# PSUM pairs assigned by kind in one attention loop of a two-block kernel

**Profiler page.** The page is one execution under the profiler, slowest core; times in us unless marked ns, Lnnn a source line. Parts: engine busy times, 40 slices in busy tenths (PEclk is TensorE's granted clock), DMA queues, the critical chain, the costliest instruction groups (busy, mean ns, idle before and its releaser), DMA issues.

```text
span 3002.5 us, 23370 instructions
## 1 busy us (share of the span) xinstructions
PE 2639.8 (88%) x8074; PEld 1387.7 (46%) x8074; DVE 1573.3 (52%) x3510; ACT 651.6 (22%) x1573; POOL 547.8 (18%) x523
## 2 busy tenths in 40 slices
PE   8998999999998999999999988889877777777776
PEld 3684446666444444356657533445432323232222
DVE  1106335443106991266634676647675676758554
ACT  2114220001001002156511112212121221222111
POOL 0000000000000000000001343334434434434332
PEclk9997899999999999999999998999999899999999
DMA  3220023343221221000236999999999999999997
GB/s 137 99 84 1 22 84 140 140 168 128 90 77 64 84 79 49 14 1 1 81 117 253 380 377 384 398 392 411 411 419 404 387 420 420 420 420 420 420 420 313
DMA packets 87156, 685.25 MB, mean 228 GB/s; under 512 B 9960, under 2 KB 10600, under 8 KB 12800
## 3 DMA queue, kind: packets, MB, share of 16 engines
q0 software_dynamic: 73728, 536.90, 44.0%
q1 hardware_dynamic: 11264, 141.82, 12.4%
q10 hardware_dynamic: 2048, 5.03, 0.5%
HBM read 681.62 MB, written 2.10 MB: 228 GB/s over the span
## 4 chain that ended last, share of the span: by engine, by line
PE 64%; DMA 23%; DVE 8%; ACT 3%; issue 1%; POOL 0%; ACTq 0%; DVEq 0%
PE psum L345 34%; DMA weights<-in_experts,expert 12%; PE psum L896 12%; DMA slot<-in_experts,expert 11%; PE psum L829 3%; PE psum L738 3%; PE psum L683 2%; PE psum L796 2%; DVE slot L1835 2%; PE psum L760 1%; DVE weights L1835 1%; PE psum L811 1%; PE psum L746 1%; ACT spare_row L1292 1%; PE psum L519 1%
## 5 line engine op out<-in xcount | busy, mean ns | idle before, releaser
L896 PE MATMUL psum<-slot,spare_row 128*128 128x512 f32 x1096 | 518.6, 618 | 123.0 <-ACT spare_row L1292 120.6
L896 PE MATMUL psum<-weights,spare_row 128*128 128x512 f32 x952 | 457.2, 625 | 152.4 <-ACT spare_row L1292 145.8
L1835 DVE CUSTOM_DVE_ANT_0 slot<-slot,hT 128x1024 f32<-128x1024 f32 x274 | 333.6, 1222 | 198.2 <-DMA slot<-in_experts,expert 196.6
L345 PE MATMUL psum<-xnT,weights 128*128 128x257 f32 (+2 forms) x1568 | 423.8, 432 | 2.8 <-DVE xnT L1341 2.8
L896 PEld LDWEIGHTS psum<-slot,spare_row 128*128 128x128 f32 x1096 | 207.0, 196 | 410.9 <-issue 211.9
L1889 POOL DMA_INDIRECT weights<-in_experts,expert x238 | 253.2, 1064 | 767.6 <-PE psum L896 399.2
L1835 DVE CUSTOM_DVE_ANT_0 weights<-weights,hT 128x1024 f32<-128x1024 f32 x238 | 290.0, 1223 | 182.8 <-DMA weights<-in_experts,expert 181.8
L896 PEld LDWEIGHTS psum<-weights,spare_row 128*128 128x128 f32 x952 | 180.1, 198 | 416.9 <-ACT spare_row L1292 215.1
L1889 POOL DMA_INDIRECT slot<-in_experts,expert x274 | 291.4, 1064 | 418.6 <-PE psum L896 404.0
L345 PEld LDWEIGHTS psum<-xnT,weights 128*128 128x128 f32 x1568 | 298.8, 191 | 118.5 <-issue 82.2
L1287 ACT ACTIVATE coef<-hidden 128x2 f32<-128x2 f32 (+1 forms) x257 | 52.2, 203 | 1004.5 <-DVE hidden L1835 1004.5
(11 more groups left out here) (320 smaller groups left out, 2534.0 us busy)
## 6 DMA issues: line engine op xcount, KB each, us to landing
weights<-in_w_mod SPq DMA_DIRECT2D x12, 2048.0 KB, 8.7
weights<-in_w_up SPq DMA_DIRECT2D x11, 2048.0 KB, 7.7
weights<-in_w_in SPq DMA_DIRECT2D x8, 2048.0 KB, 8.7
weights<-in_w_pq SPq DMA_DIRECT2D x8, 2048.0 KB, 10.4
weights<-in_w_out SPq DMA_DIRECT2D x6, 2048.0 KB, 8.7
weights<-in_w_in_t SPq DMA_DIRECT2D x4, 2048.0 KB, 10.7
weights<-in_w_down SPq DMA_DIRECT2D x4, 2048.0 KB, 7.8
weights<-in_w_o_mla SPq DMA_DIRECT2D x4, 2048.0 KB, 8.7
```

What stands on the lines that cost most here:

```text
L345: last = pe.matmul(out, lhsT, rhs, start=start and n == 0, stop=stop and n == len(pairs) - 1)
L896: last = pe.matmul(acc.pair[:, half, :], k.diags[pick % 8], k.slots[slot][:, D + half * 512:D + (half + 1) * 512], start=h0 == 0 and j == ...
L1835: ins = dve.tensor_tensor_reduce(slot[:, 0:D], slot[:, 0:D], k.h2[:, i, :], 1.0, 0.0, ALU.mult, ALU.add, hid[:, j:j + 1])
```

**Timings so far.**

| what | value |
|---|---|
| time, median of 3 (lowest, highest) | 2998.38 us (2997.67, 3006.76) |
| profiled execution: time, span | 3003.84 us, 3002.5 us |
| TensorE busy in the span | 2639.8 us, 88% |
| VectorE, ScalarE, GpSimd busy | 1573.3, 651.6, 547.8 us |
| 1276 to 1496 us (attention): TensorE, VectorE, ScalarE busy of 220.00 us | 207.62, 138.02, 132.46 us |
| the same stretch: granted TensorE clock, DMA share | 0.98, 0.05 |

**Computes.**

```python
def attend(qn, qr, kn, kr, v):
    """qn (B,Q,H,NOPE) qr (B,Q,H,ROPE) kn (B,K,H,NOPE) kr (B,K,ROPE) v (B,K,H,V)."""
    s = jnp.einsum('bqhd,bkhd->bhqk', qn, kn) + jnp.einsum('bqhd,bkd->bhqk', qr, kr)
    p = jax.nn.softmax(s.astype(jnp.float32) * ATTN_SCALE, axis=-1).astype(v.dtype)
    return jnp.einsum('bhqk,bkhd->bqhd', p, v)
```

**Change tried.**

`Psum` learns to give out banks from a named set of pairs, each set with a rotation of its own. In the attention loop, scores rotate in pairs 0 and 1, transposes always take pair 2, and queries, keys and weighted values share pair 3. Nothing else is edited; the order of the instructions on each engine stays as it is.

```diff
+        self.own = {}
+
+    def bank(self, n, among):
+        if among:
+            at = self.own.get(among, 0)
+            at += at % n
+            self.own[among] = at + n
+            return 2 * among[at // 2 % len(among)] + at % 2
         while self.at % n or (self.at % 8) // 2 in self.held:
             self.at += 1
-        b = self.at % 8
         self.at += n
+        return (self.at - n) % 8
+
+    def use(self, key, reads=1, n=1, among=None):
+        b = self.bank(n, among)
...
+        for_scores, for_turned, for_rest = (0, 1), (2,), (3,)
+
         def queries(g):
             for v in range(2):
-                u = take(("q", g, v))
+                u = take(("q", g, v), among=for_rest)
...
-            u = take(("q_rope", g))
+            u = take(("q_rope", g), among=for_rest)
...
-            v = take(("q_swap", g))
+            v = take(("q_swap", g), among=for_rest)
...
-            u = take(("k", p), n=2)
+            u = take(("k", p), n=2, among=for_rest)
...
-            u = take(("a_s", c), n=2)
+            u = take(("a_s", c), n=2, among=for_scores)
...
-            u = take(("a_t", c), n=2)
+            u = take(("a_t", c), n=2, among=for_turned)
...
-            u = take(("a_v", p, q))
+            u = take(("a_v", p, q), among=for_rest)
```

More of the change, by code:

```diff
@@ L99, in __init__ @@
         self.count, self.at, self.held, self.of, self.emptied = [0] * 8, 0, set(), {}, [None] * 8
-    def use(self, key, reads=1, n=1):
+        self.own = {}
[5 more added lines that the diff above has]
+            return 2 * among[at // 2 % len(among)] + at % 2
         while self.at % n or (self.at % 8) // 2 in self.held:
             self.at += 1
-        b = self.at % 8
         self.at += n
+        return (self.at - n) % 8
+    def use(self, key, reads=1, n=1, among=None):
+        b = self.bank(n, among)
         empty = [e for e in dict.fromkeys(self.emptied[b:b + n]) if e]
@@ L335, in tensor_program, with take @@
     ident = k.ident
-    def take(key, reads=1, n=1):
-        u = ps.use(key, reads, n)
+    def take(key, reads=1, n=1, among=None):
+        u = ps.use(key, reads, n, among)
         for e in u.empty:
```

**Estimate beforehand.** The prediction took TensorE as the bound where the change acts. Losses of 17.6, 10.0, 10.5 and about 3 us summed to 41 us more, giving 3039 us, between 3027 and 3052.

**Effect.** Change in run time: +1.4%.

The changed kernel took 3045.25 us (median of 4 runs, 3038.46 to 3048.99) against 3001.86 us for the kernel before on the same chip: a ratio of 1.0141, 95% interval 1.0122 to 1.0161, or 43.4 us more by the medians. The profiled execution took 3047.74 us and spans 3046.4 us.

A forecast was written before the change was run, and what follows sets the result against it.

The forecast's parts named there:

- four terms: Attention losses: 17.6 us in groups without keys, 10.0 with keys, 10.5 with queries and keys, about 3 at both ends.
- TensorE bounds the attention, so little can be won: Attention: TensorE is busy in 22.83 of 23.30 us of eight steps, leaving little waiting that separate banks could remove.
- Transposes wait because the copy is held behind the exponential: Attention: each set of six transposes waits for ScalarE's copy of the set before; the set of 1351.21 loses 1.3 us.
- A group without keys loses 1.95 us: Attention, 9 groups: two waits of 1.3 us, about 0.65 of the second covering a wait already there; 17.6 us.
- A group with keys loses 3.35 us: Attention, 3 groups: second transpose wait hides behind keys' matmuls; weighted values wait 2.0 us more for the keys' bank; 10.0 us.
- Its own two terms: Group with keys: 1.3 us for the set of transposes that waits, 2.0 us for weighted values needing the keys' bank.
- A group with queries too loses 3.5 us: Attention, 3 groups with queries and keys: 3.5 us lost each, an estimate; 10.5 us together.
- About 3 us for the first steps and the last three transposes: Attention's first steps and last three transposes, which follow one another: about 3 us lost.
- What the attention loses reaches the end: The attention stretch feeds everything after it, so its loss, 41 us, should reach the kernel's end.
- The rival in the prediction: Attention: copies out before the next set, no new wait, 4 us won, 2995 us; chances 0.02 faster, 0.03 within 0.3%.

**Why the prediction was right.**

The forecast was 3039 us (3027 to 3052); the measured time is 3045.25 us. The forecast for the attention, 41 us more, came out at 41.3. Its four terms missed by +0.4, -0.3, +0.9 and -0.8 us, so part of that closeness is luck. Of the 6 us between the two times, 3.5 are the kernel before, which the forecast took at 2998.38 us and which measured 3001.86 beside the changed kernel; some 2 lie outside the attention.

The main cause: with one PSUM pair for all transposes, a set of six must wait until ScalarE has copied out the set before, and that copy stands behind an exponential in ScalarE's order. With that pair alone fixed, and everything else rotating, the kernel took 3028.33 us, and the attention, 212.3 us before and 253.6 us after, took 240.3 us: 28.0 of the 41.3 us. The rest comes from the last pair, which queries, keys and weighted values share: about 9 us from the weighted values that wait for the keys' copies, and about 4 in the three groups with queries. With two pairs for the transposes it took 3007.51 us, ratio 1.0014 with an interval that includes 1.

Point by point:

- *TensorE bounds the attention, so little can be won.* It was busy in 203.87 of 212.30 us. The run with two pairs for the transposes, and all other kinds in the other two, was no faster than the kernel before.
- *Transposes wait because the copy is held behind the exponential.* In the changed kernel the copy begins 2.33 us after its transposes (1358.14 to 1360.47) and the next set starts 3.18 us after them instead of 1.95. With the copy put ahead of the exponential, one pair was enough but for the first steps and the last three sets: the transposes' waits fell from 28.1 to 3.7 us and the kernel took 3015.88 us. The same reordering of the kernel before gave 2998.26 us, ratio 0.9979, so it is the late copy that the pair exposed. The Trainium skill, Perfetto Trace Analysis, section "Matmuls", says that independent matmul groups should rotate through different banks so that the copying out of one overlaps the next group's matmuls. The trace agrees: in the kernel before a set started in another pair at 1351.21, and the copy of the set before ran beside it from 1351.59.
- *A group without keys loses 1.95 us.* It lost 2.00 (13.30 against 11.30). Of four sets two wait, as forecast. Each wait is 1.06 us of idle time and puts the next set 1.23 us later, where the forecast had 1.3; and 0.51 us ahead of the weighted values are won back, where it had 0.65. These small misses nearly cancel.
- *A group with keys loses 3.35 us, as the second wait hides behind the keys' matmuls and the weighted values wait for the keys' copies.* It lost 3.23 (15.25 against 12.02): 1.23 for the one set that waits, and 1.95 because the weighted values started 2.69 us after the last set instead of 0.74, where the forecast had 2.0. (Its own two terms, 1.3 and 2.0, make 3.3; the sum hardly moves by that.) With the weighted values in the scores' pairs these waits, 8.8 us in six places, went, and the kernel took 3034.59 us.
- *A group with queries too loses 3.5 us,* which was given as an estimate. It lost 3.81 (22.92 against 19.11). Here the weighted values wait 1.06 us for the keys' copies instead of 1.87, but the keys themselves wait about 0.9 us for VectorE to read the swapped queries out of the pair they share; the prediction had no separate term for that wait.
- *About 3 us for the first steps and the last three transposes.* 2.2 us were left for them (41.3 less 39.1), nearly all of it in the last three transposes.
- *What the attention loses reaches the end.* It lost 41.3 us and the median 43.4. From the end of the attention to the end of the span the changed kernel took 1511.7 us, the kernel before 1506.9, and the other five profiles 1502.6, 1504.6, 1505.7, 1509.9 and 1510.8. The one with 1510.8 keeps the old rotation of banks, so the 4.8 us lie within the scatter of that part and are no effect that can be shown.

The rival in the prediction, that the copies would be out before the next set is due, was not so: the transposes waited for them in 27 places. The Trainium skill, Perfetto Trace Analysis, section "Optimization Strategy", says that the same gap repeating on the engine that should be saturated can mean that there is not enough PSUM for the next tile. The trace shows such gaps, 1.06 us before 21 of the 27 waiting sets; but the run with the copy moved shows that the same pair was enough in the regular groups once it came free earlier.

**What to carry to other kernels.**

Before banks are split by kind, go through what each pair's next user will wait for: when the last reader of that pair gets to it in its own engine's order, not how long the read takes. A copy of 0.80 us held a pair until 3.1 us after its transposes began, because it stood behind an exponential; two pairs hid that, one did not, and the earlier copy made one enough. A kind that shares a pair with another inherits the other's readers: weighted values that used to wait for nothing from the keys waited 8.8 us for their copies.

**What had not been expected of the hardware.**

After the same idle gaps the granted clock fell in some profiles and not in others. The last weighted values follow three single sets of transposes, the last two of which wait 0.90 us each. In the 4 us up to the start of these values (at 1531.86 in the changed kernel, at 1509.50 in the run with the copy ahead of the exponential) TensorE was busy for 1.75 and 1.85 us. Of each kernel two windows follow, the first of which holds that start; first the changed kernel, then that run:

```profile
1529.00:1533.00 4.00, 2.11 (x19) 1.59 (x20) 0.00 (x0) 1.62 (x2) 0.00 (x0) 1.00 0.01 4
1533.00:1537.00 4.00, 4.00 (x27) 3.14 (x24) 1.56 (x2) 0.00 (x0) 0.00 (x0) 1.00 0.31 79
```

```profile
1506.00:1510.00 4.00, 2.11 (x16) 1.40 (x16) 0.00 (x0) 1.62 (x2) 0.00 (x0) 0.77 0.01 4
1510.00:1514.00 4.00, 4.00 (x22) 2.54 (x20) 0.00 (x0) 0.00 (x0) 0.00 (x0) 0.50 0.00 0
```

The first kept a granted clock of 1.00 (2.4 GHz) and the values took 2.81 us. The second fell to 0.50 (1.2 GHz) and they took 5.39 us, which is 2.6 us of that run's attention. Of two more runs with the same gaps, the one with only the transposes in a pair of their own stayed at 1.00 there (2.81 us), and the one with the weighted values in the scores' pairs came to 0.62 over these values (4.50 us). What makes the difference is not shown. In one of the changed kernel's regular groups, from 1356.80 to 1370.10 us, with two idle gaps of 1.06 us, the clock stayed at 1.00.
